# Attention units in pairs on the halves of TensorE's array, part of the gate sums on TensorE, the softmax factor on ScalarE

## What was changed

1. *Pairs of units.* `scores(p)` now takes both key-value groups of a pair index p: six matmuls, alternating between the two row halves, one bank each. `values(p)` takes both units' turned probabilities with 128 columns each, in the two column halves. Channels of the output are regrouped by key-value group on the host. The slopes are no longer in four bias tiles but in one, a factor 4 per pair of heads in the query norm and a scale in `add_bias`. There are four `sc_sb` buffers.
2. *Factor.* VectorE only makes the factor (reciprocal times gate); ScalarE scales the 128x512 probabilities (`p_scale`).
3. *Gate sums.* `gate_acc` 2 and 3 (four sums) go; `gate_rows` multiplies those weights on TensorE with silu(c) as the stationary side, eight matmuls of 128x512 beside the two with ones.
4. *Recurrence.* 1 - a^2 is had from (1 + a)^2 times a tanh of half the argument; the squares on ScalarE go, and the square root with its two table loads moves ahead of the keys' copies.
5. *Order.* Gates of the recurrence between the first tiles, both query halves at the start, value tiles 2 and 3 behind the first scores, the first half of the recurrence's output projection ahead of the last turns, and the weights in another order and other slots.

```diff
 def scores(...)
-            for n, (qp, kp) in enumerate(((1, 0), (0, 0), (0, 1))):
-                last = mm(bank(B_S[u % 2]), q_st[rows, qp, a % 2, :], k_st[rows, b, kp, :], start=(n == 0), stop=(n == 2))
+            for n, (qp, kp) in enumerate(((1, 0), (0, 0), (0, 1))):
+                for kv in range(KV):
+                    rows = slice(kv * HD, kv * HD + HD)
+                    last = mm(bank(B_S[kv]), q_st[rows, qp, a2, :], k_st[rows, b, kp, :], start=(n == 0), stop=(n == 2))
...
 def values(...)
-                for e in range(2):
-                    last = mm(ps[e * HD:e * HD + HD, B_O, a * OWN:(a + 1) * OWN], v_sb[:, b, a // 2, kt, :], pt[u % 2][:, kt, e * HD:e * HD + HD],
-                              start=(u == 0 and kt == 0), stop=False)
+                for kv in range(KV):
+                    last = mm(ps[kv * HD:kv * HD + HD, B_O, a2 * P:(a2 + 1) * P], v_sb[:, b, kv, kt, :], pt[kv][:, kt, :],
+                              start=(p == 0 and kt == 0), stop=False)
...
+        def gate_rows():
+            pe.wait_ge(gate_used, 2)
+            for half in range(2):
+                mm(ps[half * OWN:half * OWN + OWN, B_GATE, :], ones[:, 0:OWN], gacc[:, half * 512:half * 512 + 512], start=True, stop=False)
+            for n in range(2, 4):
+                item_wait(pe, ("gate", n))
+                r = raw_of(("gate", n))[:].rearrange("p (j n) -> p j n", j=2)
+                for j in range(2):
+                    for half in range(2):
+                        last = mm(ps[half * OWN:half * OWN + OWN, B_GATE, :], c_silu[:, 2 * n + j:2 * n + j + 1].broadcast_to([P, OWN]),
+                                  r[:, j, half * 512:half * 512 + 512], start=False, stop=(n == 3 and j == 1))
...
 def factor(u):
             link(v.reciprocal(fac[:, u:u + 1], den[:, u:u + 1]))
-            v.tensor_scalar(sc_sb[u % 3][:], sc_sb[u % 3][:], fac[:, u:u + 1], gates[:, 1 + u % 2, u // 2:u // 2 + 1], ALU.mult,
-                            ALU.mult).then_inc(p_scaled, 1)
+            v.tensor_tensor(fac[:, u:u + 1], fac[:, u:u + 1], gates[:, 1 + b, a:a + 1], ALU.mult).then_inc(fac_ready, 1)
...
+        def p_scale(u):
+            act.wait_ge(fac_ready, u + 1)
+            sc.activation(sc_sb[u % 4][:], sc_sb[u % 4][:], ACT.Identity, scale=fac[:, u:u + 1]).then_inc(p_scaled, 1)
...
 def decay(ct):
-            sc.activation(lru_x[:, ct, 0:S], lru_c[:, ct, :], ACT.Tanh, scale=p4sp[:, ct:ct + 1], bias=p4sp[:, ct:ct + 1]).then_inc(a_ready, 1)
-            act.wait_ge(a_ready, 3 * ct + 2)
-            sc.activation(lru_c[:, ct, :], lru_d[:, ct, :], ACT.Square).then_inc(a_ready, 1)
+            sc.activation(lru_x[:, ct, 0:S], lru_c[:, ct, :], ACT.Tanh, scale=p2sp[:, ct:ct + 1], bias=p2sp[:, ct:ct + 1]).then_inc(a_ready, 1)
...
+        def lru_root(n):
+            act.wait_ge(a_ready, 4 * (n + 1))
+            two = slice(2 * n, 2 * n + 2)
+            sc.activation(lru_x[:, two, 0:S], lru_x[:, two, 0:S], ACT.Sqrt, scale=0.25).then_inc(sqrt_ready, 1)
...
-                                           ("w", 4), ("w", 5), ("gate", 2), ("w", 6), ("w", 7), ("gate", 3), ("w", 8), ("w", 9), ("w", 10), ("w", 11)]
+                                           ("w", 5), ("gate", 1), ("w", 6), ("w", 7), ("gate", 2), ("gate", 3), ("w", 8), ("w", 9), ("w", 10), ("w", 11)]
```

More of the change, by code:

```diff
@@ L124, in build_program @@
     a_lo = [sb(f"a_lo{n}", [P, WA], r_a + 3072 + 6144 * n, F32R) for n in range(A_HL)]
-    bias = sb("bias", [P, PAIRS, S], r_a)
-    sc_sb = [sb(f"sc_sb{n}", [P, S], r_a + 8192 + 2048 * n) for n in range(3)]
+    bias = sb("bias", [P, S], r_a)
+    sc_sb = [sb(f"sc_sb{n}", [P, S], r_a + 2048 + 2048 * n) for n in range(4)]
     z_raw = [sb(f"z_raw{n}", [P, 256], r_t + 6144 - 2048 * n) for n in range(2)]
@@ L408, in act_program @@
         hi(PKV[0])
-        hi(PKV[1])
         act.wait_ge(xlru_done, 1)
@@ L459, in rg_act, with own_bias @@
                 sc.activation(lru_d[rows, ct, :], ps[other, B_RG[1], :], ACT.Tanh, scale=0.5, bias=hb[rows, 1, ct:ct + 1]).then_inc(rg_tanh, 1)
[L461 removed]
+        act.wait_ge(cols_ready, 13)
         act.wait_ge(lam_step, 16)
[L464 to L470 removed]
+        def own_bias():
+            act.wait_ge(bias_added, 2)
+            sc.activation(bias[:], bias[:], ACT.Identity, scale=slope[:, 0:1]).then_inc(bias_ready, 1)
+            sc.activation(bias_c[:], bias_c[:], ACT.Identity, scale=slope[:, 0:1]).then_inc(bias_ready, 1)
         def decay(ct):
@@ L549, in act_program @@
                           scale=0.5).then_inc(z_tanh, 1)
+        pt_copy(4)
+        pt_copy(5)
+        act.wait_ge(cs_sub, 1)
+        for a in range(PAIRS):
+            sc.activation(c_s[:, a, :], c_s[:, a, :], ACT.Exp, scale=0.25 ** a).then_inc(cs_exp, 1)
+        prob(6)
+        prob(7)
+        act.wait_ge(lru_h_ready, CT)
+        sc.activation(y_sq[:], lru_h[:, :, S0:S], ACT.Square).then_inc(l_sq, 1)
+        p_scale(6)
+        p_scale(7)
+        pt_copy(6)
         pt_copy(7)
@@ L589, in dve_program @@
         v.memset(rs_y[:], 0.0).then_inc(consts_ready, 1)
+        for e in range(2):
+            v.memset(slope[e * HD:e * HD + HD, :], 0.5 ** (e + 1)).then_inc(cols_ready, 1)
+        for a in range(PAIRS):
+            v.memset(q_four[:, a:a + 1], 4.0 ** a).then_inc(cols_ready, 1)
         dve.wait_ge(c_tanh, 1)
@@ L1072, in keys_turned, with hidden @@
                 last.then_inc(kt_mm, 1)
-        def hidden():
+        def hidden(js):
             for w in range(2):
@@ L1078, in hidden @@
             pe.wait_ge(cx_ready, 16)
-            pe.wait_ge(g24_tanh, 1)
-            for j in range(16):
+            for j in js:
                 var, j8 = j // 8, j % 8
@@ L1213, in out_project @@
                 item_wait(pe, ("w", p + half))
-            for cc in range(CT):
+            for cc in ccs:
                 for half in range(2):
```

470 lines of the change are left out of this document (231 added, 239 removed).

## What the kernel has to compute

```
mod = silu(c) @ w_ada + b_ada ; shift, scale, gate = split(mod)
h = rms_norm(x) * (1 + scale) + shift ; proj = h @ w_in
y_lru = rms_norm(rg_lru(conv(x_lru))) * silu(z_lru)
o = g0 * compressed attention + g1 * selected attention + g2 * window attention
y_nsa = rms_norm(o) * silu(z_nsa)
out = x + gate * (concat(y_lru, y_nsa) @ w_out)
```

## Baseline

| | us |
|---|---|
| median of 3 runs (154.75 to 156.19) | 154.79 |
| the profiled execution's own time | 155.56 |
| its span, core 4, the slowest | 153.8 |
| spans of the eight cores | 151.5 to 153.8 |
| TensorE matmul busy in the span | 135.7 (88%) |
| VectorE busy | 119.3 (78%) |
| ScalarE busy | 74.2 (48%) |
| mean granted TensorE clock, cores 1 and 4 | 0.989 and 0.943 |
| moved by DMA, core 4, 110.3 to 122.7 us | 332 GB/s |

### Profiler output for the unedited kernel

How to read it: one execution, slowest core, us unless ns; L and a number is a source line. 1 busy time by engine, 2 the same in 40 slices (tenths; PEclk the granted TensorE clock), 3 DMA queues, 4 the chain that set the end, 5 groups by cost and what they waited for, 6 DMA issues and landing times.

```text
span 153.8 us, 2428 instructions; the slowest of 8 cores (151.5 to 153.8 us)
## 1 busy us (share of the span) xinstructions
PE 135.7 (88%) x918; PEld 99.9 (65%) x918; DVE 119.3 (78%) x260; ACT 74.2 (48%) x125; POOL 6.5 (4%) x19
## 2 busy tenths in 40 slices
PE   2649859999989989999999999999794989999970
PEld 1149847888767766999577766966553756885410
DVE  1288889999999998999973499978957999961231
ACT  3393242323331269830156999898494344435200
POOL 4000000000000014500000000000000000000000
PEclk9999999999999999999999999999999955558999
DMA  4999999999999969999999000298999994100002
GB/s 94 226 296 316 321 336 333 321 327 352 328 310 353 339 224 277 277 272 368 292 332 377 38 4 0 102 273 264 303 345 322 341 347 181 54 4 0 0 0 70
DMA packets 6223, 35.83 MB, mean 233 GB/s; under 512 B 706, under 2 KB 962, under 8 KB 2884
## 3 DMA queue, kind: packets, MB, share of 16 engines
q1 hardware_dynamic: 6130, 35.55, 72.3%
q10 hardware_dynamic: 82, 0.14, 0.2%
HBM read 35.42 MB, written 0.26 MB: 232 GB/s over the span
## 4 chain that ended last, share of the span: by engine, by line
PE 45%; DVE 34%; ACT 9%; issue 5%; DMA 4%; DVEq 0%
DVE raw L659 12%; PE ps L1012 5%; PE ps L1022 5%; PE ps L1216 5%; PE ps L1083 5%; PE ps L1013 4%; DVE a_lo L676 4%; DMA xc<-x_t 4%; DVE h_hl L681 3%; PE ps L976 3%; PE ps L1191 3%; PE ps L1180 3%; PE ps L1060 3%; PE ps L1000 2%; PE ps L1200 2%
## 5 line engine op out<-in xcount | busy, mean ns | idle before, releaser
L976 PE MATMUL ps<-h_hl,a_hi 128*128 128x512 f32 x96 | 25.8, 411 | 3.1 <-ACT h_hl L405 3.1
L976 PEld LDWEIGHTS ps<-h_hl,a_hi 128*128 128x128 f32 x96 | 18.7, 199 | 8.8 <-issue 4.9
L659 DVE CUSTOM_DVE_ANT_0 raw<-raw,c_b,xc 128x1024 f32<-128x1024 f32 x16 | 19.9, 1278 | 0.0
L405 ACT ACTIVATE h_hl<-xc,mod 128x512 fp32r<-128x512 f32 x8 | 5.8, 723 | 24.2 <-DVE xc L669 24.2
L1012 PE MATMUL ps<-hi,h_hl 128*128 128x256 f32 x64 | 16.0, 289 | 0.0
L1013 PE MATMUL ps<-hi,h_hl 128*128 128x256 f32 x64 | 15.6, 282 | 0.0
L1012 PEld LDWEIGHTS ps<-hi,h_hl 128*128 128x128 f32 x64 | 12.2, 191 | 2.0 <-issue 2.0
L976 PE MATMUL ps<-h_hl,a_lo 128*128 128x512 f32 x48 | 13.4, 419 | 0.0
L1013 PEld LDWEIGHTS ps<-hi,h_hl 128*128 128x128 f32 x64 | 12.2, 191 | 0.0
L503 ACT ACTIVATE sc_sb<-sc_sb,negmax 128x512 f32<-128x512 f32 x8 | 5.7, 718 | 12.2 <-DVE negmax L883 12.2
L1000 PE MATMUL ps<-raw,h_own 128*64 128x256 f32 x96 | 11.6, 384 | 0.0
(11 more groups left out here) (201 smaller groups left out, 242.9 us busy)
## 6 DMA issues: line engine op xcount, KB each, us to landing
raw<-w_p SPq DMA_DIRECT2D x12, 1024.0 KB, 14.4
raw<-ada SPq DMA_DIRECT2D x8, 1024.0 KB, 14.3
w<-w SPq DMA_DIRECT2D x2, 2048.0 KB, 15.6
raw<-gate_w SPq DMA_DIRECT2D x4, 1024.0 KB, 14.3
a_raw<-w_a SPq DMA_DIRECT2D x8, 384.0 KB, 14.9
xc<-x_t SPq DMA_DIRECT2D x3, 512.0 KB, 9.2
xc<-x_t SPq DMA_DIRECT2D x1, 568.0 KB, 5.7
bd<-w_rg SPq DMA_DIRECT2D x1, 256.0 KB, 11.2
```

The source lines that it names most:

```text
L659: v.tensor_tensor_reduce(out=r[:, part], in0=r[:, part], in1=c_b[:], scale=0.5, scalar=b_col[:, part, k:k + 1], op0=ALU.mult, op1=ALU.add, ...
L976: last = mm(dst, w[k % A_HL][:, m * P:(m + 1) * P], a[:, k, :], start=(k == 0 and n == 0), stop=(k == KC - 1 and n == 2))
```

## Forecast, written ahead of the run

VectorE was taken to set the pace up to 59.4 us, TensorE from there to 100.6. First scores 98.7, work 39.2 and waits 2.6 gave 140.5; clock 4.1 made 144.6, or 150.4 us on the median's scale, range 146.5 to 154.2.

## Measured

The edit saved 5.4% of the run time.

The changed kernel takes **146.9 us** (median of 4 runs, 146.58 to 147.0), the kernel before 154.79, the median of the three runs shown above; the ratio leaves out a fourth run of it, at 167.01, which ran in the slower state. The ratio is 0.946, with a 95% interval of 0.940 to 0.952. Run again on another chip it took 146.75 against 155.52, ratio 0.942 (0.936 to 0.948). The forecast was 150.4 us with a range of 146.5 to 154.2. The time lies at the lower end, outside the 148.0 to 152.5 of the main case and where the first rival stood (the clock stays up, 146.3 to 147.7, chance 0.18).

A forecast was written before the change was run, and what follows sets the result against it.

The forecast's parts named there:

- the main case: Whole kernel: forecast of 150.4 us with its own bounds of 148.0 to 152.5, chance 0.55.
- The clock, 4.1 us: TensorE's granted clock on the slowest core: one fall of 10.3 us, at 0.40 a us, adds 4.1 us.
- Work of 39.2: TensorE's work behind the first scores at full clock: 39.2 us, from 38.3 before with the savings and additions.
- First scores at 98.7: Start of attention: 100.57 less 2.9 for two value tiles moved behind, plus 1.0 of waiting for keys.
- A pair's scores in 0.89: TensorE's scores: six matmuls in two row halves overlap and take 0.89 us a pair, 3.6 for 6.9 in all.
- Value products 0.94: TensorE's value products: 0.94 us a pair, bounds 0.62 to 1.24; 3.8 for 5.0 in all.
- Gate matmuls 4.6: TensorE behind the last turn: ten gate matmuls instead of two, 4.6 us for 0.9, on the path in full.
- Waits of 2.6 us: TensorE behind the first scores: waits of 0.6 (third pair), 1.0 (its value product), 1.0 (first output matmuls); 3.3 before.
- VectorE 8 us less busy: VectorE, a sign: four gate sums and eight scalings go, eight small products come, some 8 us less busy.
- no overlap: Rival on TensorE's pairs: scores cost 3.6 and compressed scores 0.8 more, 154.8 us, no change; chance 0.10.
- ScalarE as the bound: Rival: pairs wait for ScalarE's in-order queue, 1.5 us each, 6 for 2.6: 153.8 us; chance 0.10.
- The long fall: Rival: clock falls at the first turns, about 104 us, until the gate's matmuls end: 162 us, slower; chance 0.07.

The follow-up runs named there:

- f2: Changed kernel with two dead activations (root, exponential) on ScalarE ahead of the factor of units 2 and 4: 152.18 us, 5.4 more than the changed kernel.
- f3: f2 plus 20 dead matmuls on TensorE ahead of the compressed scores: 169.42 us on a chip at clock 0.81, median span 152.8 on cores at 1.00.
- the second set: Second of three sets of follow-up runs, with the changed kernel again (146.75 us) and three variants of it; the kernel before has median span 152.1 us there.
- f1: Changed kernel with both head groups' six score matmuls of a pair on one row half: 150.47 us, 3.7 more than the changed kernel.
- g1: Changed kernel with both VectorE reliefs undone (gate sums 2 and 3, factor scaling): 158.48 us on a chip at clock 0.81, median span 147.8 on cores at 1.00.
- e1: Changed kernel with each group's three score matmuls issued in a block: 159.08 us at clock 0.81; span 143.9 on cores at 1.00, changed kernel 144.0.
- e2: Changed kernel with gate sums 2 and 3 back on VectorE, spread over the pairs: 155.03 us at clock 0.81; 0.4 faster by cores at 1.00.
- g2: Changed kernel with value tiles 2 and 3 back ahead of the first pair's scores: 162.26 us at clock 0.81; span 147.7 on cores at 1.00, 3.7 more.

## Review

### Why the prediction came out as it did

- **The clock, 4.1 us, is the step that failed.** I took one fall of 10.3 us, because "such stretches remain". On no core did it fall before the last matmul had ended: 1.00 up to 141 us on core 6, and a mean of 0.991 to 0.999 on the eight. Fewer waits remained than I credited (1.9 us for 2.6), and f2 and f3 show that TensorE's waits can bring the fall. How few keep it away is not shown.
- **What the falls had cost.** In the kernel before, core 1 waited 6.0 us behind 100 us, at a mean clock of 0.989, and took 152.5 us; core 4 waited 3.3, at 0.943, and took 153.8. I read this so that what a slower TensorE loses in speed it partly does not wait for. On the chip of the second set the cores of the kernel before at 0.985 to 0.989 have 150.1 to 151.2 us, the changed kernel's 142.8 to 144.9: by these, an estimate, some 6.5 of the run's gain of 8.7 us would come without the deep falls, and about 2 are theirs. In the profiled run shown ahead the two cores at 0.989 took 152.0 and 152.5, hardly less than the others, so it may be none.
- *Luck in the rest.* Without the clock's term the sum is 146.3, 0.6 below the measured 146.9. Errors cancel in it. The end of the last matmul came at 139.93, 0.6 earlier than the 140.5 added up: first scores 0.9 later, work behind them 38.4 for 39.2, waits 0.7 less. Behind it what I took as unchanged grew: 0.2 from there to the end of the span, 0.3 from the span to the execution's own time, and the profiled execution lay 0.1 above the median, not 0.77.
- *Work of 39.2*: 0.8 too much. I counted a turn as 0.59 each; two in a row take 1.02 (105.71 to 106.73), and the eight 4.1 for 4.7. The gate's matmuls took 0.25 less too.
- *First scores at 98.7*: they came at 99.64. The wait for the keys was 0.55, not 1.0. But the gates' four matmuls, which I cost at nothing, waited twice (0.27 and 0.20 us), and TensorE's stretch began 0.44 us later. Some 0.5 us I can't place. The two value tiles took 2.98 us (100.54 to 103.52), and my own bounds for them in the kernel before, 97.36 to 100.4, make 3.0 and not the 2.9 of the sum; it is taken off ahead of the scores and added behind them, so it cancels.
- *A pair's scores in 0.89*: 0.90, and f1 shows why. *Value products 0.94*: 0.92. *Gate matmuls 4.6*: 4.35 (128.20 to 132.55).
- *Waits of 2.6 us*: 1.9, at the three places named: 0.32 for 0.6, 0.85 for 1.0, 0.71 for 1.0. ScalarE's scaling is 0.66 us (two in 1.33), where I took 0.65.
- *VectorE 8 us less busy*: 110.2 us for 119.3.
- *Rivals*: no overlap is refuted by the rows and priced by f1 at 2.9 us, not 4.4: the compressed scores are not in it. ScalarE as the bound did not come. The long fall, from the first turns on, did not come; the nearest is g1's core 5, at 0.50 from 125.0 to 135.2 us.
- What each part is worth, by undoing it: the overlap 2.9, the order of the first scores 3.7, VectorE's two reliefs 3.8 together and close to nothing one by one. These add up to 10.4 where the whole gain is 8.1; my reading, which no run tests, is that they protect the same stretch from the same waits. The new form of the recurrence and the other order of the weights were not undone.

### What to carry to other kernels

Where a fallen clock stands in the profile, don't carry it over as a cost of its own: ask what the change does to the waits ahead of it, and give a forecast for both levels: g1's 3.5 us of added waits came with a clock of 0.59 from 122.7 to 135 us, where an output product took 3.68 us for 1.94. Before work is moved from a busy engine to the one that sets the end, look for the stretch in which the first will be idle after the move; here the sums put there, with the gate's matmuls and a copy placed later too, were worth 3.2 us, and the same sums spread evenly 0.4 at most. And undo parts together as well as one by one.

### What was new about the hardware

- In the pairs' scores two row halves ran their matmuls side by side even when each half's three were issued in a block. The six at the first pair took 0.97 us three and three (e1, core 1), 0.96 interleaved (changed kernel, core 6, line at 99.64 above) and 1.66 in one half (f1, core 7, line at 99.38 above). The row of e1:

```profile
99.61 0.97 PE L1213 MATMUL ps<-k_st,q_st 64*128 64x512 f32 x6
```

- A granted clock of 0.81 came and stayed, on some cores and not on others of the same die, as in e1's profiled run (cores 0 to 3 are one die; span and mean clock):

```profile
core 0: 143.0 us, clock 0.996
core 1: 144.8 us, clock 0.997
core 2: 156.1 us, clock 0.848
core 3: 156.6 us, clock 0.846
```

  Core 2 by stretch, from 25 to 40 us, in the columns of the result's first view:

```profile
25.00:30.00 5.00, 5.00 (x23) 4.08 (x22) 4.96 (x9) 1.65 (x3) 0.00 (x0) 1.00 1.01 334
30.00:35.00 5.00, 5.00 (x21) 4.15 (x20) 4.96 (x9) 1.65 (x3) 0.00 (x0) 0.84 0.97 340
35.00:40.00 5.00, 5.00 (x20) 4.15 (x19) 4.96 (x9) 1.65 (x4) 0.00 (x0) 0.81 1.01 330
```

  It stays at 0.81 up to 140 us, and so does core 3; cores 0 and 1 have 1.00 from the start to 141 us. What sets it is not shown. On the changed kernel's schedule it cost 12 us of 144 (e1), and 9 with the gate's matmuls away (e2).
- One thing stays open: in f1 the clock fell on two of eight cores though TensorE waits no more behind the first scores than in the changed kernel (1.7 us in all for 1.9, but 1.4 for 0.7 ahead of the output product). In g2 one wait of 1.95 us was followed by a fall on core 5 and by none on core 4. In f2 and f3 idleness brings the fall (a fall on eight cores of eight with a wait of 3.3 us, on none of six with it filled), but these runs do not say how much of it is needed.
